# Loads of the output projection queued one tile ahead, experts chosen before places are read, and no clearing of semaphores between phases

**Trace summary.** The page is one execution under the profiler, slowest core; times in us unless marked ns, Lnnn a source line. Parts: engine busy times, 40 slices in busy tenths (PEclk is TensorE's granted clock), DMA queues, the critical chain, the costliest instruction groups (busy, mean ns, idle before and its releaser), DMA issues. The chain is left out here.

```text
span 2758.5 us, 38851 instructions
## 1 busy us (share of the span) xinstructions
PE 2516.8 (91%) x12088; PEld 1975.1 (72%) x12089; DVE 1686.4 (61%) x2630; ACT 1352.1 (49%) x1830; POOL 268.0 (10%) x360
## 2 busy tenths in 40 slices
PE   6899999988873999999999999999999999994897
PEld 5566777766762777878877878798879988873343
DVE  6566543342335887766778777766766677663553
ACT  3344444452112666655656665656655656552121
POOL 1111011100112000000000000000000000001220
PEclk8999999988885999999999999999999999997899
DMA  3064414433445999876969696966876668674531
GB/s 119 9 211 138 138 54 138 145 105 120 142 76 172 320 360 352 303 255 220 329 251 360 231 342 219 343 220 227 299 261 218 227 224 305 217 270 159 195 136 58
DMA packets 329511, 584.05 MB, mean 212 GB/s; under 512 B 17464, under 2 KB 106040, under 8 KB 329376
## 3 DMA queue, kind: packets, MB, share of 16 engines
q1 hardware_dynamic: 302720, 497.88, 51.8%
q0 software_dynamic: 16192, 47.11, 5.4%
q10 hardware_dynamic: 10528, 38.15, 4.0%
HBM read 496.53 MB, written 86.56 MB: 211 GB/s over the span
## 5 line engine op out<-in xcount | busy, mean ns | idle before, releaser
L1574 DVE TENSOR_TENSOR e_lo<-e_raw,e_hi 128x2048 fp32r<-128x2048 f32 x346 | 790.5, 2286 | 183.6 <-ACT e_hi L1404 183.2
L1404 ACT ACTIVATE e_hi<-e_raw 128x2048 fp32r<-128x2048 f32 x346 | 659.9, 1912 | 186.8 <-PE e_prod L1342 90.7
L1302 PE MATMUL e_prod<-e_xT,e_hi 128*128 128x448 f32 x1456 | 485.4, 384 | 1.8 <-ACT e_y L1431 1.7
L1304 PE MATMUL e_prod<-e_xT,e_lo 128*128 128x224 f32 x1664 | 410.5, 267 | 0.0
L1280 PE MATMUL e_prod<-e_hi,e_xT 128*128 128x512 f32 x1216 | 399.3, 400 | 1.1 <-issue 1.1
L1304 PEld LDWEIGHTS e_prod<-e_xT,e_lo 128*128 128x128 f32 x1664 | 326.5, 196 | 6.1 <-issue 2.1
L1302 PEld LDWEIGHTS e_prod<-e_xT,e_hi 128*128 128x128 f32 x1456 | 283.4, 195 | 21.0 <-ACT e_y L1431 5.0
L1280 PEld LDWEIGHTS e_prod<-e_hi,e_xT 128*128 128x128 f32 x1216 | 232.3, 191 | 57.0 <-issue 3.7
L1280 PE MATMUL e_prod<-e_lo,e_xT 128*128 128x512 f32 x608 | 243.1, 400 | 0.0
L1342 PE MATMUL e_prod<-e_hi,e_act_hi 128*128 128x512 f32 x568 | 229.6, 404 | 0.0
L1342 PE MATMUL e_prod<-e_hi,e_act_lo 128*128 128x512 f32 x568 | 224.1, 394 | 0.0
(11 more groups left out here) (303 smaller groups left out, 3734.8 us busy)
## 6 DMA issues: line engine op xcount, KB each, us to landing
e_raw<-in_w_e_dram SPq DMA_DIRECT2D x384, 1024.0 KB, 9.5
scratch_y<-m_zeros SPq DMA_DIRECT2D x23, 2048.0 KB, 10.4
scratch_y<-e_y ACTq DMA_DIRECT2D x32, 512.0 KB, 8.1
m_w_raw<-in_w_in_dram SPq DMA_DIRECT2D x24, 512.0 KB, 4.4
scratch_y<-e_y ACTq DMA_DIRECT2D x13, 384.0 KB, 9.6
m_prob<-in_x_dram SPq DMA_DIRECT2D x8, 512.0 KB, 3.9
m_w_raw<-in_w_out_dram SPq DMA_DIRECT2D x8, 512.0 KB, 4.2
m_kT<-in_x_dram SPq DMA_DIRECT2D x8, 512.0 KB, 4.1
```

Source lines behind the costliest of these rows:

```text
L1302: nc.tensor.matmul(out[:, :, 0:BR], w_hi[:, k, cols], xT[:, kk, :, :], start=kk == 0, stop=False)
L1304: ins = nc.tensor.matmul(out[:, 1, 0:BR], w_lo[:, k, cols], xT[:, kk, 0, :], start=False, stop=False)
L1404: nc.scalar.activation(hi[c % (AHEAD + 1)][:, :, :], raw[c % RAW][:, :, :], ACT.Copy).then_inc(s("hi"), 1)
L1574: nc.vector.tensor_tensor(lo[slot][:, :, :], raw[c % RAW][:, :, :], hi[slot][:, :, :].bitcast(F32), ALU.subtract).then_inc(s("lo"), 1)
```

**Starting point.**

| | before |
|---|---|
| time, median of 3 runs | 2760.22 us (2757.28 to 2761.31) |
| profiled execution | 2760.14 us |
| its span | 2758.5 us |
| mean granted TensorE clock | 0.946 of full |
| PE busy | 2516.8 us (91%) |
| DVE busy | 1686.4 us (61%) |
| ACT busy | 1352.1 us (49%) |
| POOL busy | 268.0 us (10%) |
| mean DMA traffic | 212 GB/s |

**Task.**

```python
h = x + hybrid_mixer(rms_norm(x, g_attn), ...)      # input projection, 4 differential and 8 forgetting heads,
...                                                 # then mixed @ w_out
logits = xf @ w_router + b_router                   # xf = rms_norm(h, g_moe), 32 experts
top_vals, top_idx = lax.top_k(logits, TOP_K)        # TOP_K = 4
gates = jax.nn.softmax(top_vals, axis=-1)
counts = jnp.zeros((N_EXPERTS,), jnp.int32).at[flat_e].add(1)
...
h = xb @ w1[e] + b1[e]                              # one expert on the rows that chose it
...
return act @ w2[e] + b2[e]
...
gate = jax.nn.sigmoid(rms_norm(h, g_ple[i]) @ w_ple_gate[i])
h = h + gate * (p[i] @ w_ple_proj[i])
return rms_norm(h, g_final)
```

**Patch.**

- The sync engine issues the loads of the output projection's `stage` one tile ahead: tiles 0 and 1 at first, then tile t+1 before it waits for the sum of tile t-1 and loads x for tile t.
- On ScalarE `high_stage` stands behind the copy of the transposed probabilities and the two exponentials of its step.
- Tiles of the choice of experts (`top`, `top_f`, `neg_top`, `gsum`, `chosen`) are doubled. VectorE reads the places of tile t out of PSUM first, then chooses for tile t+1, and then does the rest of `put` and `share` for tile t. The last `share` stands behind the pass table. The matmul for the counts goes into the group of the last place count and uses its own columns of PSUM.
- Semaphores are no longer cleared between phases; one barrier stays. GpSimd clears and frees the mixer's in the experts' phase, behind its first gather; its block stands last in that phase. Some semaphores of the mixer are merged (`rot`, `mask`, `lam`, `gain` into `small`; the `z` ones; `zeros`; `iota`), so that some early waits are for all loads of such a group.

```diff
@@ -138,13 +138,13 @@
-        top = sb("top", [P, 8])
+        top = [sb(f"top{j}", [P, 8]) for j in range(2)]
-        top_f = sb("top_f", [P, 8])
-        neg_top = sb("neg_top", [P, 1])
-        gsum = sb("gsum", [P, 1])
+        top_f = [sb(f"top_f{j}", [P, 8]) for j in range(2)]
+        neg_top = [sb(f"neg_top{j}", [P, 1]) for j in range(2)]
+        gsum = [sb(f"gsum{j}", [P, 1]) for j in range(2)]
-        chosen = sb("chosen", [P, E_])
+        chosen = [sb(f"chosen{j}", [P, E_]) for j in range(2)]
...
@@ -328,11 +328,12 @@
                     sp.wait_ge(s("o"), LAST_UNIT)
                     sp.wait_ge(s("score0"), LAST_UNIT)
                     sp.wait_ge(s("score1"), LAST_UNIT)
-                if t >= 2:
-                    sp.wait_ge(s("stage_lo"), t - 1)
-                sp.dma_start(stage[t % 2][:, 0:NU - 1, :],
-                             dram["mix"].rearrange("k p t -> p k t")[:, 0:NU - 1, t * P:(t + 1) * P]
-                             ).then_inc(s(f"stage{t % 2}"), 16)
+                for ahead in ((0, 1) if t == 0 else (t + 1,) if t + 1 < NT else ()):
+                    if ahead >= 2:
+                        sp.wait_ge(s("stage_lo"), ahead - 1)
+                    sp.dma_start(stage[ahead % 2][:, 0:NU - 1, :],
+                                 dram["mix"].rearrange("k p t -> p k t")[:, 0:NU - 1, ahead * P:(ahead + 1) * P]
+                                 ).then_inc(s(f"stage{ahead % 2}"), 16)
                 if t:
                     sp.wait_ge(s("h1"), 2 * t)
                 sp.dma_start(x_again[:, :], dram["x"][0, ds(t * P, P), :]).then_inc(s("x_again"), 16)
...
@@ -490,24 +491,24 @@
-                if 0 <= n - OUT + 1 < NT:
-                    high_stage(n - OUT + 1)
                 if n >= 1 and n - 1 < NG:
                     copy_probT(n - 1, 0)
                 if n < NG:
                     exp(n, 0)
                     exp(n, 1)
+                if 0 <= n - OUT + 1 < NT:
+                    high_stage(n - OUT + 1)
...
@@ -732,9 +733,12 @@
                     pe.wait_ge(s("place_read"), NT - 1)
                 pe.wait_ge(s("chosen"), t + 1)
                 pe.wait_ge(s("chosen_sum"), t + 1)
-                nc.tensor.matmul(proj[:, E_:2 * E_], earlier[:, :], chosen[:, :], start=True, stop=False)
-                nc.tensor.matmul(proj[:, E_:2 * E_], ones[:, :], chosen_sum[:, :], start=False, stop=True
-                                 ).then_inc(s("place"), 1)
+                nc.tensor.matmul(proj[:, E_:2 * E_], earlier[:, :], chosen[t % 2][:, :], start=True, stop=False)
+                ins = nc.tensor.matmul(proj[:, E_:2 * E_], ones[:, :], chosen_sum[:, :], start=False, stop=True)
+                if t == NT - 1:
+                    nc.tensor.matmul(proj[:, 2 * E_:3 * E_], ones[:, :], chosen[t % 2][:, :], start=True, stop=False)
+                    ins = nc.tensor.matmul(proj[:, 2 * E_:3 * E_], ones[:, :], chosen_sum[:, :], start=False, stop=True)
+                ins.then_inc(s("place"), 1)
 
             pe.wait_ge(s("ident"), 16)
             for t in range(NT):
...
@@ -789,14 +793,12 @@
                 if 0 <= n - OUT - 2 < NT:
                     route(n - OUT - 2)
                 if 0 <= n - OUT - 3 < NT:
                     count(n - OUT - 3)
-            pe.wait_ge(s("chosen_sum"), NT + 1)
             pe.wait_ge(s("place_read"), NT)
-            nc.tensor.matmul(proj[:, 0:E_], ones[:, :], chosen_sum[:, :], start=True, stop=True).then_inc(s("place"), 1)
             pe.wait_ge(s("spread"), 1)
             nc.tensor.matmul(proj[:, 0:3 * NPASS], ones[0:NPASS, :], spread[0:NPASS, :, :].rearrange("p a n -> p (a n)"),
                              start=True, stop=True).then_inc(s("tabled"), 1)
...
@@ -954,23 +956,27 @@
                 nc.vector.scalar_tensor_tensor(hn[t % 2], h1[t % 2][:, :], h_rstd[:, t % 2:t % 2 + 1], g_moe[:, :],
                                                ALU.mult, ALU.mult).then_inc(s("hn"), 1)
 
+            def read_place(t):
+                dve.wait_ge(s("place"), t + 1)
+                if t == NT - 1:
+                    own.step(nc.vector.tensor_copy(counts[:, :], proj[:, 2 * E_:3 * E_]))
+                nc.vector.tensor_copy(n_tmp[:, :], proj[:, E_:2 * E_]).then_inc(s("place_read"), 1)
+
             def put(t):
                 oh = onehot[:, t, :, :]
-                dve.wait_ge(s("place"), t + 1)
-                nc.vector.tensor_copy(n_tmp[:, :], proj[:, E_:2 * E_]).then_inc(s("place_read"), 1)
                 dve.wait_ge(s("place_read"), t + 1)
                 own.step(nc.vector.tensor_tensor(place_e[:, :, :], oh, n_tmp[:, :].unsqueeze(1).broadcast_to([P, TOPK, E_]), ALU.mult))
                 settle(dve, s)
                 own.step(nc.vector.tensor_reduce(place[:, t, :], place_e[:, :, :], AX.X, ALU.add))
-                nc.vector.tensor_tensor(chosen_sum[:, :], chosen_sum[:, :], chosen[:, :], ALU.add).then_inc(s("chosen_sum"), 1)
-                own.step(nc.vector.scalar_tensor_tensor(row_no[:, :], top_f[:, 0:TOPK], float(T), place[:, t, :], ALU.mult, ALU.add))
+                nc.vector.tensor_tensor(chosen_sum[:, :], chosen_sum[:, :], chosen[t % 2][:, :], ALU.add).then_inc(s("chosen_sum"), 1)
+                own.step(nc.vector.scalar_tensor_tensor(row_no[:, :], top_f[t % 2][:, 0:TOPK], float(T), place[:, t, :], ALU.mult, ALU.add))
                 nc.vector.tensor_copy(lists_i[:, t, :], row_no[:, :]).then_inc(s("lists"), 1)
 
             def share(t):
                 dve.wait_ge(s("gates"), t + 1)
                 gt = gates[:, t * TOPK:(t + 1) * TOPK]
...
@@ -1083,12 +1089,13 @@
                 if 0 <= n - OUT - 2 < NT:
                     read_logits(n - OUT - 2)
                 if 0 <= n - OUT - 3 < NT:
+                    read_place(n - OUT - 3)
+                if 0 <= n - OUT - 2 < NT:
+                    choose(n - OUT - 2)
+                if 0 <= n - OUT - 3 < NT - 1:
                     put(n - OUT - 3)
                     share(n - OUT - 3)
-                if 0 <= n - OUT - 2 < NT:
-                    choose(n - OUT - 2)
-            dve.wait_ge(s("place"), NT + 1)
-            own.step(nc.vector.tensor_copy(counts[:, :], proj[:, 0:E_]))
+            put(NT - 1)
             own.step(nc.vector.tensor_scalar(n_pass[:, :], counts[:, :], 0.0, None, ALU.is_gt))
             for b in range(1, -(-T // BR)):
                 own.step(nc.vector.scalar_tensor_tensor(n_pass[:, :], counts[:, :], float(b * BR), n_pass[:, :], ALU.is_gt, ALU.add))
@@ -1108,6 +1115,7 @@
             own.step(nc.vector.tensor_scalar(tab[:, 1:2], tab[:, 1:2], float(E_ * T), None, ALU.min))
             nc.vector.tensor_tensor(spread[:, :, :], ident[:, 0:NPASS].unsqueeze(1).broadcast_to([P, 3, NPASS]),
                                     tab[:, :].unsqueeze(2).broadcast_to([P, 3, NPASS]), ALU.mult).then_inc(s("spread"), 1)
+            share(NT - 1)
             dve.wait_ge(s("tabled"), 1)
             own.step(nc.vector.tensor_copy(g["table"][:, 0:3 * NPASS], proj[0:1, 0:3 * NPASS]))
             own.step(nc.vector.tensor_copy(g["table"][:, 3 * NPASS:], pass_end[0:1, E_ - 1:E_]))
...
@@ -1685,6 +1664,36 @@
...
+            free("m_")
+            with pool.Fori(0, NPASS - 1) as p:
+                with pool.If(rows_left(pool, p) > 0):
+                    for b in range(PB):
+
+                        pool.wait_ge(s(f"x{b}"), 16 * p + 16)
+                    fetch_numbers(first_row(pool, p + 1))
+                    gather(p + 1)
 
 
 def phase_finish(nc, dram, g, sem, out):
...
@@ -2007,11 +2016,12 @@
                 sems[name] = nc.alloc_semaphore(name=name)
             return sems[name]
 
-        def clear():
-
-            nc.clear_and_free_semaphores(list(sems.values()))
-            sems.clear()
-            nc.all_engine_barrier()
+        def free(prefix):
+
+            names = [name for name in sems if name.startswith(prefix)]
+            nc.clear_and_free_semaphores([sems[name] for name in names])
+            for name in names:
+                del sems[name]
 
         def sb(name, shape, dt=F32):
             return ctx.enter_context(nc.sbuf_tensor(name, shape, dt))
@@ -2020,9 +2030,9 @@
              "dense": sb("dense", [P, NT, E_]), "y_row": sb("y_row", [P, NT * TOPK], I32),
              "table": sb("table", [1, 3 * NPASS + 1], I32)}
         phase_mixer(nc, dram, g, sem)
-        clear()
-        phase_experts(nc, dram, g, sem)
-        clear()
+        nc.all_engine_barrier()
+        phase_experts(nc, dram, g, sem, free)
+        nc.all_engine_barrier()
         phase_finish(nc, dram, g, sem, out)
 
 
```

More of the change, by code:

```diff
@@ L289, in _ @@
             sp.dma_start(inv_freq[:, :], dram["c_inv_freq"]).then_inc(s("pos"), 16)
-            sp.dma_start(rot[:, :], dram["c_rot"]).then_inc(s("rot"), 16)
-            sp.wait_ge(s("wf_zero"), 1)
+            sp.dma_start(rot[:, :], dram["c_rot"]).then_inc(s("small"), 16)
+            sp.wait_ge(s("zeros"), 3)
```

(89 more changed lines are left out.)

**Effect.** Run time stayed within half a per cent, down by 0.46%.

| | before | after |
|---|---|---|
| time, median (range) | 2760.22 us (2757.28 to 2761.31) | 2746.87 us (2744.14 to 2749.60) |
| ratio, 95% interval | | 0.9954 [0.9939, 0.9968] |
| span of the profiled execution | 2758.5 us | 2746.2 us |
| mean granted TensorE clock | 0.946 | 0.952 |

A forecast was written before the change was run, and what follows sets the result against it. The prediction took TensorE, starved by late stage loads, to bound the output projection's stretch; gains of 21 + 3.5 + 4 = 28.5 us took 2760.2 to about 2732 us, range 2717 to 2748.

The forecast's parts named there:

- The loads of the output projection: Output projection: stage loads issued late leave ScalarE waiting and TensorE idle; loading ahead gains 21 of some 26 us.
- The choice ahead of the places: Mixer's end: most of 2.8 us of DVE work leaves the last tile's chain; no cost in other steps was named.
- contention of stores and loads: Output projection: clearing stores, stage loads and stores of h collide in shorter steps; slower case, about 2770 us, chance 0.03.
- The clock: TensorE behind gaps in the output projection: fewer gaps mean an estimated 5 to 8 us less at the low clock.
- The mixer's tail: Mixer's end, where nothing overlaps: shorter chain for the last tile, last share and separate count gone; 3.5 us gained.
- The borders: Between phases, where VectorE waits 9.55 us at the barrier: dropping clearing gains 2 us at each of two, 4 us.
- The experts' phase: Most of the span, after the mixer: only shifted in time, no gain or loss counted.
- clearing inside this phase delays its second gather: Experts' phase: semaphore clearing there holds up the second gather; part of the slower case, about 2770 us, chance 0.03.

**Why the forecast was right in its direction and wrong in its size.**

The forecast was 28.5 us of gain and 13.4 us came. The main cause of the measured outcome: the early loads of the output projection win 26 to 28 us, and VectorE's new order, the choice of experts ahead of the work on the places, takes about 15 us of that away again, through GpSimd's queue and then through TensorE's clock. With the early loads alone the kernel took 2727.95 us, 26.2 us less than the kernel before on that chip; with the full change but the work on the places (`put` and `share`) ahead of the choice again it took 2728.13 us (ratio 0.9901 against 0.9954 for the full change, 14.6 us); with the order of the choice changed and the loads left late it took 2774.48 us, 16.8 us more than the kernel before by its ratio of 1.0061.

- **The loads of the output projection: right in mechanism, too small in size.** The forecast counted 21 us of an expected 26 for the load of the projection's input tile (the stage load), which sat behind the sum, the load of x and a clearing store while ScalarE stood still in front of its exponentials. The load of x for tile 4, which goes out when tile 3 of the eight tiles is summed, is issued 27.2 us earlier after the change, and with the loads moved alone the router's logits of tile 6 are read 28.5 us earlier. It was too cautious to hold back 5 us for the sum, the router's reads and the stores. With the holes went the low clock: the windows from 640 to 660 us show a granted clock of 0.87 and 0.62 before, and 1.00 in both after. By the Trainium skill, "TensorE: Matmul & The Clock Gate", section "What's actually happening", the array is throttled by default and activity releases it, to 2.4 GHz from 1.2 GHz; the trace agrees, with a window granted 0.50 right behind a hole of 5.0 us, and 1.00 where TensorE had no holes.
- **The choice ahead of the places: the step that failed.** The forecast priced it only where it helps, at the mixer's end, and its cost in every step at nothing. It named contention of stores and loads as the way to a loss, and did not follow who waits for the results that come later. In each step from tile 4 on, VectorE makes the indices of four scatters for GpSimd (`put`). Behind the choice they come 2.9 us later (6.8 us after the load of x instead of 3.9). GpSimd is then in the scatters until 736.77 us, while the mean for its next power of 0.57 us has been there since 733.03. VectorE waits 4.37 us ahead of the norm instead of 1.60 us, and TensorE waits for VectorE. The steps took 31.0, 24.0 and 23.4 us instead of 27.4, 20.3 and 20.0, and up to the logits of tile 6 another 6.2 us more: 16.8 us in all. With the four scatters moved behind the next step's power, and the choice still ahead, VectorE's wait was 0.69 us and the kernel took 2718.27 us (ratio 0.9870).
- **The clock: right where holes close, not followed where they open.** The forecast gave back clock in the early steps and did not ask what new holes cost in the late ones. Over the whole stretch from the load of x for tile 4 to the logits of tile 6, the same 388 matmuls were busy for 80.9 us before and 89.1 us after, at a granted clock of 0.83 and 0.75. So 8.2 of the 16.8 us are slower matmuls, and the other 8.6 us are idle time. The two belong together: 32 equal matmuls took 7.09 us behind a hole of 5.00 us, and 3.79 us behind one of 0.42 us when the scatters came later. In the kernel before, the hole in front of them was 3.94 us and they took 7.09 us too, but TensorE's low clock in the next steps was shorter: the second one shows 0.92 before and 0.79 after.
- **The mixer's tail: nearly right.** 3.5 us were forecast for the end of the mixer. From the logits of tile 6 to VectorE's last operation it took 25.9 us before and 23.1 us after, 2.8 us less; with the work on the places first again 25.7 us, so 2.6 us of it are the order's.
- **The borders: the share of clearing was too large.** The forecast put 2 us of clearing at each of two borders, 4 us in all. Clearing was worth 0.8 to 0.9 us at the first and 0.44 us at the second, 1.3 us. Of the 9.55 us that VectorE waited at the barrier, 4.4 us passed until the last scatter had landed in memory, 0.9 us were clearing, and the other 4.2 us stand there after the change too. VectorE ended 13.2 us earlier after the change, but the last scatter was issued only 10.5 us earlier, as GpSimd issued twelve back to back, and landed only 7.7 us earlier, 14.3 us after its issue instead of 11.5. So 5.5 us of the lead were lost at the barrier. The 2.8 us that are due to the landing are no more than it varies: in a kernel with the same order and the same spacing of its last twelve scatters, where only the clearing was put back, the last one took 11.4 us.
- **The experts' phase: not just shifted.** It took 1652.2 us before and 1648.9 us after, from its first load to its last store. In the other runs it took from 1647.4 to 1655.6 us, with no pattern by what was changed. These 3.3 us are part of the 12.3 us between the two spans, and their cause is open. The forecast's fear that clearing inside this phase delays its second gather did not come true: the fetch of its row numbers is issued 17.5 us after the phase's first load before, and 17.4 us after the change.

The sum of the two traces: 27.2 us from the loads, less 16.8 for the late steps, 2.8 more from the tail, less 5.5 for the last scatters' issue and landing, 0.9 for clearing at the first border, 3.3 in the experts' phase and 0.4 at the second border make 12.3 us.

**What to carry to other kernels.**

When two pieces of work on one engine are swapped, follow the one that comes later to every reader, and look at what stands behind that reader in its own queue: here a power of 0.57 us waited behind four scatters that waited for the delayed result. What a hole costs TensorE is more than its length when the granted clock is low behind it; half of the loss here was that. A gain at the end of a pipeline has to be set against what the same order costs in each of its steps. A wait at a barrier belongs to whoever arrives last, and that may be a transfer issued 14 us before it lands.

**What the runs showed of the hardware.**

- GpSimd issues a scatter of 128 entries every 1.26 us (0.96 us busy and 0.30 us of issue), but they land more slowly. After the change the last twelve were issued from 819.90 to 834.36 us, 14.5 us, and landed from 823.4 to 848.7 us, 25.3 us: the time to landing grows from 3.5 to 14.3 us. It varies between kernels with the same spacing: three others that issued their last twelve within 14.4 to 14.5 us show 10.7, 11.2 and 11.4 us for the last one. Where pauses spread the twelve over 17.2 to 18.3 us, it took 7.7, 8.6 and 11.5 us. By the Trainium skill, "DMA: Bandwidth & Descriptors", section "Latency and other measured facts", a DMA from GpSimd has a first-byte latency of about 1 us, spent on emission; the 0.96 us of GpSimd for one scatter here are close to that. By the Trainium skill, "DMA: Bandwidth & Descriptors", section "Anatomy of one DMA — SWDGE (gpsimd) path", the fixed cost of one is about 2.0 us. By that, as an estimate, each of these small scatters would land some 2 us after its issue; here the first of the twelve took 3.5 us and the last seven times the 2 us. The measurement decides.
- Moving those scatters out of the way of one operation of 0.57 us was worth 0.84% on top of the change (0.9870 against 0.9954), more than the change itself had brought.
- The granted clock behind a hole of TensorE shows in 32 equal matmuls of 128x64 in one step: they took 7.09 us behind holes of 3.94 us (kernel before) and 5.00 us (after), 7.03 us behind one of 2.57 us, 6.79 us behind one of 2.46 us (loads ahead alone), and 3.79 us behind one of 0.42 us (scatters one step later).
